# Second group's decay logs masked by an addition on GpSimd; the passage between the two mixers with its last norm in halves and diagonal matrices for four channel tiles

## The chip, the cores and the metric

The kernel is one program on one core of a Trainium2 chip. Its time is the device time of one execution in microseconds (us). The engines are TensorE (PE in the profile; PEld is its weight load), VectorE (DVE), ScalarE (ACT), GpSimd (POOL) and SyncE (SP), which issues most DMAs. Each engine takes its instructions in order; between engines only semaphores order the work. TensorE's clock is granted in two levels, 1.2 and 2.4 GHz; the profile gives the share of full speed.

## The reference

Two transformer-like blocks on a sequence of 512 rows with 1024 channels, float32, one after the other.

- First block: input projection, dilated window attention, a state-space scan (Mamba-2), output projection, and `x = layer_norm(alpha * x + out)`.
- Second block: its first part (a gated delta net) starts with `h = rms_norm(x) * (1 + scale) + shift`, then projects `h` with `w_in`, runs a causal convolution, and then a chunked recurrence over 16 heads of 128. The recurrence needs, for each head and each chunk of 128 rows, the matrix `exp(cs[l] - cs[j])` for `l >= j` and 0 for `l < j`, where `cs` is the running sum of the decay logs. An output projection, a gate, a residual and a last norm close the block.

For the change two things matter: the norm `x * rsqrt(mean(x * x) + 1e-6)` of the first block's output, and the mask that makes the decay matrix zero on one side of the diagonal.

## The kernel before, in words

Rows are kept as 4 row tiles of 128 (TT = 4), channels as 8 channel tiles of 128 (KT = 8). Every product in a projection is made of three float32r products of high and low parts (`three_products`, L121).

**End of the first block** (`rest_of_scan` of each engine in `scan_and_output`). For each row tile t VectorE adds the last half of the output projection (L1572), takes mean and variance (L1587, L1636), subtracts and scales (L1638), and multiplies and adds (L1643), which releases ScalarE. ScalarE squares the 1024 columns and sums them into `row_f[t]` (L1435), GpSimd turns the sum into the norm's factor by a multiply-add and a power (L1451, L1454). For t = 0 to 2 ScalarE then writes the scaled rows to `tok[:, t, 0:1024]` (L1440), which the second block calls `xn`. At the end all engines meet before the next block of instructions starts (the profile names this L407).

**Start of the second block** (`second_mixer`). VectorE scales row tile 3 into `xn` (L2907, semaphore `xn_ok`). TensorE turns `xn` channel tile by channel tile (`turn_x`, L2041): four transposes, one for each row tile, give one PSUM bank. Channel tiles 0 to 3 are turned first; tile 4 + kk is turned just ahead of the first product with index kk of the input projection, so tile 4 stands ahead of the very first product. For each turned tile ScalarE makes the high part (L2505) and VectorE the low part (L2914, L2917; `low_ok`), which the products wait for.

**Decay matrices.** `steps[:, j]` holds the running sums of heads 2j and 2j+1 (128 x 1024 values). GpSimd subtracts each row's own sum (`log_decay_steps`, L2787), VectorE takes the maximum with `beyond`, which is 1e30 on the side to be masked and 0 elsewhere (`clip`, L2940), ScalarE takes exp(-steps) (`exps`, L2540). This is done four times for group i = 0 in the convolution, and four times for group i = 1 while group 0's recurrence runs.

**The recurrence** (`chunk_part` and `chunk_products`). For each group i, each j (two heads) and each of four chunks c, TensorE, VectorE and ScalarE hand small products to each other; `fill(n)`, n = 0 to 15, puts other work between the links. In group 0 VectorE's clips for group 1 are such fills, at (j, n) = (0, 5), (0, 14), (2, 14), and the fourth stands at the end of the group. ScalarE's exps for group 1 are fills at (1, 2), (2, 2), (3, 6), and the fourth stands behind `squares(1, 0)`. GpSimd's order in group 0 is: a weight split `out_rest(0)`, `log_decay_steps(1, 0)` and `(1, 1)`; at j = 1 the gating of head pair 0 (`gate_heads`, `norm_factor`, `finish`), `log_decay_steps(1, 2)`, `out_rest(1)`; at j = 2 the gating of pair 1; at j = 3 that of pair 2 and `log_decay_steps(1, 3)`; then `begin(1)`, `out_rest(2)` and the gating of pair 3.

## Time and profile before

| | us |
|---|---|
| median of 3 runs | 1032.76 |
| lowest and highest | 1031.65, 1033.18 |
| profiled execution, its own time | 1038.04 |
| its span, first to last instruction | 1036.1 |

The profile is of one execution. A line of the timeline gives start, duration, engine, line of the kernel, operation, output and inputs, shape and count, and in brackets how long the engine sat idle before and what ended that. In a table of stretches each engine has its busy time and, in parentheses, its instructions; behind them stand the granted clock as a share of full speed, the DMA share and GB/s.

### The profile page before, as it was taken

To read this page: it belongs to the slowest core of one execution; us is meant where nothing else is said; L and a number is where in the kernel's file an instruction comes from. 1 tells how busy PE (TensorE), PEld (TensorE's weight loads), DVE (VectorE), ACT (ScalarE), POOL (GpSimd) and SP (SyncE) were. 2 spreads that over 40 slices of the span, in tenths; PEclk is the share of its full clock that TensorE was granted. 3 is DMA by queue.
4 is the path that set the end of the run, shared out by engine and by line. 5 is a ranking of instruction groups with operands and counts; after the bars stand their busy time and mean duration, and the time that the engine had idled before them with its cause. 6 is when DMAs were issued, how large, how long until landed. Compare 5 with 4: busy or idle time off the path is not lost. (4 is left out here: it accounts for less than half of the span.)

```text
span 1036.1 us, 14695 instructions
## 1 busy us (share of the span) xinstructions
PE 1009.2 (97%) x5678; PEld 817.8 (79%) x5678; DVE 645.3 (62%) x1075; ACT 432.6 (42%) x875; POOL 194.0 (19%) x166
## 2 busy tenths in 40 slices
PE   8999999999999999999999999999999898999997
PEld 5888888888776677788878888888888788878886
DVE  4254566622237778767836866686497778967726
ACT  4222323423258863342524343455423556135432
POOL 0011000000001253100100001201103456114692
PEclk9999999999999999999999999999999999989999
DMA  9267634232414262142414346544333223133402
GB/s 320 81 224 258 229 113 151 82 122 82 154 41 113 78 204 91 62 142 82 167 59 146 122 160 229 181 139 144 104 143 123 63 81 103 44 119 100 167 2 81
DMA packets 60820, 132.25 MB, mean 128 GB/s; under 512 B 6096, under 2 KB 6480, under 8 KB 60624
## 3 DMA queue, kind: packets, MB, share of 16 engines
q1 hardware_dynamic: 58304, 118.67, 34.0%
q0 software_dynamic: 2304, 12.58, 3.4%
q8 instruction: 45, 0.74, 0.3%
q14 instruction: 23, 0.19, 0.1%
q10 hardware_dynamic: 144, 0.07, 0.0%
HBM read 117.09 MB, written 14.22 MB: 127 GB/s over the span
## 5 line engine op out<-in xcount | busy, mean ns | idle before, releaser
L289 DVE TENSOR_TENSOR w_lo<-raw,w_hi 128x2048 fp32r<-128x2048 f32 x56 | 132.0, 2356 | 211.6 <-ACT w_hi L285 195.7
L285 ACT ACTIVATE w_hi<-raw 128x2048 fp32r<-128x2048 f32 x51 | 97.4, 1912 | 194.8 <-PE projections_ps L125 156.9
L123 PE MATMUL projections_ps<-projections_x_hi,w_hi 128*128 128x512 f32 x208 | 81.1, 390 | 0.4 <-ACTq L649 0.4
L125 PE MATMUL projections_ps<-projections_x_hi,w_lo 128*128 128x512 f32 x208 | 80.9, 389 | 0.0
L124 PE MATMUL projections_ps<-projections_x_lo,w_hi 128*128 128x512 f32 x208 | 80.9, 389 | 0.0
L123 PE MATMUL projections_ps<-w_hi,projections_x_hi 128*128 128x512 f32 x192 | 74.9, 390 | 0.0
L125 PE MATMUL projections_ps<-w_hi,projections_x_lo 128*128 128x512 f32 x192 | 74.7, 389 | 0.0
L124 PE MATMUL projections_ps<-w_lo,projections_x_hi 128*128 128x512 f32 x192 | 74.7, 389 | 0.0
L246 DVE SCALAR_TENSOR_TENSOR resid<-resid,mixer_cw 128x512 f32<-128x512 f32 x96 | 64.9, 746 | 0.0
L123 PE MATMUL projections_ps<-w_hi,output_m_hi 128*128 128x512 f32 x128 | 51.2, 400 | 1.8 <-DVE resid L1572 0.8
L750 POOL TENSOR_TENSOR tok<-tok,attention_recip 128x512 f32<-128x512 f32 x8 | 8.3, 1042 | 229.9 <-DVE attention_recip L839 229.9
L123 PE MATMUL mixer_ps<-mixer_ha_hi,w_hi 128*128 128x512 f32 x128 | 50.5, 394 | 0.4 <-ACTq L2517 0.4
L227 ACT ACTIVATE mixer_ring<-resid 128x512 f32<-128x512 f32 x32 | 20.3, 635 | 71.9 <-DVE resid L246 71.4
L125 PE MATMUL projections_ps<-w_hi,output_m_lo 128*128 128x512 f32 x128 | 49.9, 390 | 0.0
L124 PE MATMUL projections_ps<-w_lo,output_m_hi 128*128 128x512 f32 x128 | 49.9, 390 | 0.0
L125 PE MATMUL mixer_ps<-mixer_ha_hi,w_lo 128*128 128x512 f32 x128 | 49.9, 390 | 0.0
L124 PE MATMUL mixer_ps<-mixer_ha_lo,w_hi 128*128 128x512 f32 x128 | 49.9, 389 | 0.0
L124 PE MATMUL mixer_ps<-mixer_hb_lo,w_hi 128*128 128x512 f32 x128 | 49.8, 389 | 0.0
L125 PE MATMUL mixer_ps<-mixer_hb_hi,w_lo 128*128 128x512 f32 x128 | 49.8, 389 | 0.0
L123 PE MATMUL mixer_ps<-mixer_hb_hi,w_hi 128*128 128x512 f32 x128 | 49.8, 389 | 0.0
L123 PE MATMUL mixer_ps<-w_hi,mixer_ha_hi 128*128 128x512 f32 (+1 forms) x116 | 46.9, 405 | 1.9 <-ACT tok L2528 0.9
L123 PEld LDWEIGHTS projections_ps<-projections_x_hi,w_hi 128*128 128x128 f32 x208 | 39.1, 188 | 8.5 <-ACTq L649 0.5
(371 smaller groups left out, 2421.5 us busy)
## 6 DMA issues: line engine op xcount, KB each, us to landing
raw<-in_w_in SPq DMA_DIRECT2D x26, 1024.0 KB, 5.0
raw<-in_gdn_w_in SPq DMA_DIRECT2D x24, 1024.0 KB, 5.1
tok<-in_ada_w POOLq DMA_DIRECT2D x16, 768.0 KB, 6.3
raw<-in_w_out SPq DMA_DIRECT2D x8, 1024.0 KB, 5.0
qkv_kept<-mixer_ring SPq DMA_DIRECT2D x8, 1024.0 KB, 4.2
mixer_st<-qkv_kept SPq DMA_DIRECT2D x32, 256.0 KB, 2.9
raw<-in_gdn_w_out SPq DMA_DIRECT2D x7, 1024.0 KB, 5.6
resid<-in_att_bias SPq DMA_DIRECT2D x16, 256.0 KB, 2.7
```

The lines of the kernel that those rows point to most:

```text
L123: nc.tensor.matmul(out, w_hi, x_hi, start=first, stop=False, skip_group_check=True)
L124: nc.tensor.matmul(out, w_hi, x_lo, start=False, stop=False, skip_group_check=True)
L125: return nc.tensor.matmul(out, w_lo, x_hi, start=False, stop=last, skip_group_check=True)
L227: ins = nc.scalar.activation(dst[:, e, :], self.acc[:, e % 2, :], ACT.Silu)
L246: ins = nc.vector.scalar_tensor_tensor(out=acc, in0=src, scalar=tap, in1=acc, op0=ALU.mult, op1=ALU.add)
L285: self.nc.scalar.activation(self.hi[s][:], self.raw[s][:], ACT.Copy).then_inc(self.hi_ready, 1)
L289: engine.tensor_tensor(self.lo[s][:], self.raw[s][:], self.hi[s][:], ALU.subtract)\
L750: nc.gpsimd.tensor_tensor(gate, gate, recip[:, p % 2].unsqueeze(3).broadcast_to([P, TT, 2, HD]), ALU.mult)\
```

## The change

In the passage: VectorE's last instruction for row tile 3 and ScalarE's square are cut into two halves of 512 columns; the two sums go to `row_f` and `att_f`, the square is scaled by 1/32 beforehand, and GpSimd adds the epsilon to the first half's sum, then the second sum, then takes the power. For row tiles 2 and 3 the scaled rows are not written at once. Instead the 128 x 128 diagonal matrix of the row factors is (ScalarE for tile 2, VectorE for tile 3), and TensorE multiplies the unscaled rows with it for channel tiles 0 to 3, in place of transposes. ScalarE writes the scaled rows of both tiles after the fourth high part, and `turn_x` waits for them from channel tile 4 on.

In group 1's decay matrices: GpSimd adds `beyond` behind each subtraction, VectorE's four clips of that group go; `log_decay_steps(1, 3)` moves from j = 3 to j = 2.

```diff
+        PARTS_OF = [(slice(0, D_MODEL),)] * (TT - 1) + [(slice(0, COLS), slice(COLS, D_MODEL))]
...
-                    act.wait_ge(normed, t + 1)
-                    act.wait_ge(sum_ok, 2 * TT + t)
-                    nc.scalar.activation(junk[:], resid[:, t, :], ACT.Square, accum_out=row_f[:, t:t + 1])\
-                        .then_inc(sum_ok, 1)
+                    for n, cols in enumerate(PARTS_OF[t]):
+                        act.wait_ge(normed, t + n + 1)
+                        act.wait_ge(sum_ok, 2 * TT + t + n)
+                        nc.scalar.activation(junk[:, cols], resid[:, t, cols], ACT.Square, scale=D_MODEL ** -0.5,
+                                             accum_out=(row_f, att_f)[n][:, t:t + 1]).then_inc(sum_ok, 1)
                     if t < TT - 1:
 
                         act.wait_ge(factor_ok, ROW_FACTOR[t])
-                        nc.scalar.activation(tok[:, t, 0:D_MODEL], resid[:, t, :], ACT.Copy, scale=row_f[:, t:t + 1])
+                        if t == TT - 2:
+                            nc.scalar.activation(tok[:, t, 0:P], ident, ACT.Copy, scale=row_f[:, t:t + 1])
+                        else:
+                            nc.scalar.activation(tok[:, t, 0:D_MODEL], resid[:, t, :], ACT.Copy, scale=row_f[:, t:t + 1])
...
             def last_factor(t):
+                nonlocal steps
                 pool.wait_ge(sum_ok, 2 * TT + t + 1)
-                rsqrt(row_f[:, t:t + 1], row_f[:, t:t + 1], 1.0 / D_MODEL, EPS2)
+                pool.wait_ge(pool_step, steps)
+                row = row_f[:, t:t + 1]
+                nc.gpsimd.tensor_scalar(row, row, 1.0, EPS2, ALU.mult, ALU.add).then_inc(pool_step, 1)
+                steps += 1
+                pool.wait_ge(pool_step, steps)
+                if t == TT - 1:
+
+                    pool.wait_ge(sum_ok, 2 * TT + t + 2)
+                    nc.gpsimd.tensor_tensor(row, row, att_f[:, t:t + 1], ALU.add).then_inc(pool_step, 1)
+                    steps += 1
+                    pool.wait_ge(pool_step, steps)
+                nc.gpsimd.tensor_tensor(row, row, half_neg[:, 0:1], ALU.pow).then_inc(factor_ok, 1)
...
-                    nc.vector.scalar_tensor_tensor(out=resid[:, t, :], in0=resid[:, t, :], scalar=ln_f[:, t:t + 1],
-                                                   in1=row_b[:], op0=ALU.mult, op1=ALU.add).then_inc(normed, 1)
+                    for cols in PARTS_OF[t]:
+                        nc.vector.scalar_tensor_tensor(out=resid[:, t, cols], in0=resid[:, t, cols], scalar=ln_f[:, t:t + 1],
+                                                       in1=row_b[:, cols], op0=ALU.mult, op1=ALU.add).then_inc(normed, 1)
...
             def turn_x(e, tiles=range(TT)):
                 if e >= 4:
                     pe.wait_ge(h_ok, e - 3)
+                    pe.wait_ge(xn_ok, 3)
                 for t in tiles:
-                    tr = nc.tensor.transpose(ps[:, 4 + e % 4, t * P:(t + 1) * P], xn[:, t, e * P:(e + 1) * P], ident)
+                    out = ps[:, 4 + e % 4, t * P:(t + 1) * P]
+                    if t < TT - 2 or e >= 4:
+                        tr = nc.tensor.transpose(out, xn[:, t, e * P:(e + 1) * P], ident)
+                    else:
+                        tr = nc.tensor.matmul(out, resid[:, t, e * P:(e + 1) * P], xn[:, t, 0:P], start=True, stop=True)
...
             for e in range(KT):
+                if e == 4:
+                    for t in (TT - 2, TT - 1):
+                        nc.scalar.activation(xn[:, t, :], resid[:, t, :], ACT.Copy, scale=row_f[:, t:t + 1]).then_inc(xn_ok, 1)
                 if e == 5:
                     w.round(act, 1, 0)
...
                 nc.gpsimd.tensor_tensor(rows, rows, here, ALU.subtract).then_inc(steps_ok, 1)
+                if i:
+                    pool.wait_ge(steps_ok, at(i, 1, j, 1))
+                    nc.gpsimd.tensor_tensor(steps[:, j], steps[:, j], beyond[:].unsqueeze(1).broadcast_to([P, 8, P]), ALU.add)\
+                        .then_inc(clipped, 1)
...
-                    if i == 0 and j in (1, 3):
-                        log_decay_steps(1, 2 + j // 2)
+                    if i == 0 and j in (1, 2):
+                        log_decay_steps(1, 1 + j)
...
-            nc.vector.tensor_scalar(xn[:, TT - 1, :], resid[:, TT - 1, :], row_f[:, TT - 1:TT], None, ALU.mult).then_inc(xn_ok, 1)
+            nc.vector.tensor_scalar(xn[:, TT - 1, 0:P], ident, row_f[:, TT - 1:TT], None, ALU.mult).then_inc(xn_ok, 1)
...
-                        if i == 0 and (j, n) in CLIPS_AT:
-                            clip(1, CLIPS_AT.index((j, n)))
...
-                if i == 0:
-                    clip(1, HB - 1)
```

## Rows read from the trace of the kernel before

**Rows 1.** The page's first part: busy us, share of the span, instructions.

```profile
PE 1009.2 (97%) x5678; PEld 817.8 (79%) x5678; DVE 645.3 (62%) x1075; ACT 432.6 (42%) x875; POOL 194.0 (19%) x166
```

**Rows 2.** Who TensorE waited for from 503 us on: in all, times, longest.

```profile
PE mixer_ps L2041 <- PEq L407: 2.3, 1, 2.3
PE mixer_ps L2278 <- ACT mixer_qt L2650: 1.9, 1, 1.9
```

**Rows 3.** Timeline of the passage's start, VectorE, ScalarE, GpSimd, 498 to 503 us.

```profile
498.64 1.29 DVE L1643 SCALAR_TENSOR_TENSOR resid<-resid,output_ln_f,output_row_b 128x1024 f32<-128x1024 f32 x1
...
499.07 1.15 ACT L1440 ACTIVATE tok<-resid,row_f 128x1024 f32<-128x1024 f32 x1 [2.11 <-POOL row_f L1454]
...
501.62 0.55 POOL L1454 TENSOR_TENSOR row_f<-row_f,output_half_neg 128x1 f32<-128x1 f32 x1
...
502.90 0.75 DVE L2907 TENSOR_SCALAR tok<-resid,row_f 128x1024 f32<-128x1024 f32 x1 [1.55 <-PEq L407]
```

**Rows 4.** Timeline of the passage's end, TensorE, ScalarE, VectorE, 503 to 507 us.

```profile
503.09 4.07 PE L2041 MATMUL mixer_ps<-masks,tok 128*128 128x128 f32 x20 [2.27 <-PEq L407]
506.92 0.48 PE L123 MATMUL mixer_ps<-mixer_ha_hi,w_hi 128*128 128x512 f32 x1
...
504.75 2.78 ACT L2505 ACTIVATE mixer_ha_hi<-mixer_ps,modc,gain 128x512 fp32r<-128x512 f32 x4 [3.49 <-PE mixer_ps L2041]
...
506.34 0.48 DVE L2917 TENSOR_SCALAR mixer_ha_lo<-mixer_space,modc 128x512 fp32r<-128x512 f32 x1
```

**Rows 5.** Stretches of the passage and of 820.6 us, with the granted clock.

```profile
503.20:506.60 3.40, 3.40 (x17) 3.20 (x17) 2.60 (x4) 1.85 (x3) 0.00 (x0) 0.50 0.90 347
506.92:519.40 12.48, 12.48 (x63) 10.27 (x62) 10.56 (x16) 5.73 (x7) 0.00 (x0) 1.00 0.72 243
...
820.40:820.80 0.40, 0.40 (x6) 0.40 (x5) 0.08 (x1) 0.03 (x1) 0.40 (x1) 0.83 0.00 0
```

**Rows 6.** Timeline of TensorE, float32 products of 128 columns, at half and at full clock.

```profile
822.93 1.06 PE L2264 MATMUL mixer_ps<-mixer_R,mixer_space 128*128 128x128 f32 x4
...
871.22 1.95 PE L2171 MATMUL mixer_ps<-mixer_st 128*128 128x128 f32 x16
```

**Rows 7.** Instructions of one line: count, ns least, median, most, first and last start, shape.

```profile
L246 DVE SCALAR_TENSOR_TENSOR resid<-resid,mixer_cw x96: 742/746/749, 541.8 to 707.1; 128x512 f32<-128x512 f32 x96
L2767 ACT ACTIVATE mixer_ktok<-resid x7: 633/635/638, 1014.3 to 1026.6; 128x512 f32<-128x512 f32 x7
...
L2940 DVE TENSOR_TENSOR mixer_steps<-mixer_steps,mixer_beyond x8: 1206/1218/2079, 684.3 to 863.1; 128x1024 f32<-128x1024 f32 x8
L2787 POOL TENSOR_TENSOR mixer_steps<-mixer_steps,mixer_logs x8: 1912/1916/1921, 641.1 to 852.4; 128x1024 f32<-128x1024 f32 x8
```

**Rows 8.** Timeline of TensorE in group 0: second and third chunk of j = 0 and 2.

```profile
799.71 0.68 PE L2247 MATMUL mixer_ps<-mixer_S,mixer_st 128*128 128x128 f32 x4
803.85 0.75 PE L2247 MATMUL mixer_ps<-mixer_S,mixer_st 128*128 128x128 f32 x4 [0.36 <-DVE mixer_S L3098]
...
833.16 0.71 PE L2247 MATMUL mixer_ps<-mixer_S,mixer_st 128*128 128x128 f32 x4
836.81 0.69 PE L2247 MATMUL mixer_ps<-mixer_S,mixer_st 128*128 128x128 f32 x4
```

**Rows 9.** Timeline between the groups, VectorE and GpSimd, 863 to 868 us.

```profile
863.08 2.08 DVE L2940 TENSOR_TENSOR mixer_steps<-mixer_steps,mixer_beyond 128x1024 f32<-128x1024 f32 x1
865.71 1.23 DVE L2986 TENSOR_TENSOR resid<-mixer_ps,mixer_steps 128x1024 f32<-128x1024 f32 x1
867.99 0.68 DVE L2976 COPY mixer_ktok<-mixer_ps 128x512 f32<-128x512 f32 x1
...
864.04 1.18 POOL L2791 TENSOR_TENSOR mixer_ms<-mixer_sums,mixer_qe 128x8 f32<-128x8 f32 x1
```

**Rows 10.** The same work in group 0 and in group 1, as stretches.

```profile
787.97:799.71 11.74, 11.67 (x202) 9.14 (x200) 5.06 (x13) 6.00 (x16) 8.31 (x3) 1.00 0.38 135
912.98:929.62 16.64, 15.68 (x202) 12.75 (x200) 7.78 (x15) 7.71 (x17) 4.54 (x1) 0.70 0.28 99
```

More of the change, by code:

```diff
@@ L1894, in second_mixer @@
         TURNS_AT = {3: (0, 1), 4: (2, 3), 7: (4, 5), 8: (6, 7)}
-        CLIPS_AT = [(0, 5), (0, 14), (2, 14)]
         EXPS_AT = [(1, 2), (2, 2), (3, 6)]
@@ L2936, in select, with clip @@
                 nc.vector.tensor_scalar(bsel[:].rearrange("p h c -> p c h"), beta[:, :, heads], -1.0, None, ALU.mult).then_inc(sel_ok, 1)
-            def clip(i, j):
-                dve.wait_ge(steps_ok, at(i, 1, j, 1))
+            def clip(j):
+                dve.wait_ge(steps_ok, j + 1)
                 nc.vector.tensor_tensor(steps[:, j], steps[:, j], beyond[:].unsqueeze(1).broadcast_to([P, 8, P]), ALU.max)\
@@ L2962, in _ @@
                     for j in range(HB):
-                        clip(0, j)
+                        clip(j)
             def select_decays(i):
```

## The prediction

> **What bounds the kernel now.** I read the page's busy times first: TensorE is busy for 1009.2 us, 97% of the span, VectorE for 62%, GpSimd for 19% [rows 1]. So an edit moves the time only by moving TensorE's own work or one of its few stops. The list of who TensorE waited for names them: the largest from 503 us on is 2.3 us ahead of the turns L2041, put down to the meeting of the engines (L407), then 1.9 us behind ScalarE's `qt` in the recurrence [rows 2]. The change touches the first. Its clips lie in the stretch of the second.
>
> Then the timeline of the passage. The chain is: VectorE's L1643 from 498.64 to 499.93, ScalarE's square, GpSimd's power from 501.62 to 502.17 [rows 3], the meeting, the first turn at 503.09 [rows 4]. From there ScalarE's high parts run back to back from 504.75 (four in 2.78 us, so one each 0.66 us and 0.79 us for one alone), VectorE ends the first low part at 506.82, and the first product starts at 506.92 [rows 4]. The stretches add the clock: TensorE stood still for 2.27 us up to 503.09, and from 503.20 to 506.60 it was granted half speed (1.2 GHz), then full again [rows 5]. That half clock cost little, because in it TensorE only turns tiles ahead of ScalarE.
>
> I bring all sums to the profiled execution: 1036.1 us of span, 1038.04 us for the execution. The median shown is 1032.76 us, 5.3 us less; I put the difference on the median. Two results are the same for this kernel when they differ by less than 0.2%, 2.1 us.
>
> **The norm in halves.** L1643 on 1024 columns takes 1.29 us; a 512-column instruction of this kind takes 0.746 us [rows 3, 7], so the halves end near 498.64 + 0.68 + 0.75 = 500.07, 0.14 us later than now (0.68 is 0.746 less the 0.07 us by which neighbours overlap). ScalarE's square of 512 columns takes 0.635 us [rows 7] against 1.05 for the whole (the four of L1435), and the first half's is done by then, since tile 2's scaling (1.15 us from 499.07 [rows 3]) shrinks to 128 columns. The sum is there 0.42 - 0.14, less a gap between the two squares, that is 0.2 to 0.3 us earlier. GpSimd then adds and takes the power, as many instructions as now. **-0.2 us**, bounds -0.4 and +0.2 (if the meeting waits for something else and the extra instructions cost).
>
> **The diagonals.** VectorE's 0.75 us for tile 3 [rows 3] shrinks to a 128-column instruction, but TensorE did not wait for it: it had six turns to do first. In their place come eight float32 products (tiles 2 and 3, channel tiles 0 to 3). The 20 turns in the passage took 4.07 us, 0.2 us each at half clock [rows 4]. Two float32 products of 128 columns took 1.06 us at half clock, and eight of them 1.95 us at full clock [rows 6]: 0.45 to 0.5 and 0.22 to 0.24 each. The bounds for a product in the new place are those two; I take 0.45, because the passage runs at half clock [rows 5]. From a start at 502.9: four turns and two products to 504.6, then the two of tile 3 to 505.1 and 505.5, channel tile 2 (two turns, two products, 1.3 us) to 506.8, channel tile 3, back at full clock, to 507.4. ScalarE's high parts follow: 505.3, 505.9, 507.0, 507.7, the last ending at 508.4.
>
> **The wait for `xn_ok`.** This is the term that decides. Channel tile 4 is turned ahead of the first product, and it now waits for the scaled rows of both tiles, which ScalarE writes after its fourth high part; it can't do so earlier, as they overwrite the diagonals that channel tile 3 still reads. Each is the instruction of L1440, 1.15 us [rows 3], 1.06 in a row: 508.4 + 1.06 + 1.15 = 510.6. TensorE's queue holds nothing else: every product of the projection stands behind that wait. The turn of tile 4 then takes 0.35 us at full clock or 0.85 at half, and the first product starts at 511.0 or 511.5 in place of 506.92 [rows 4]: +4.1 or +4.6 us. Nothing hides it. TensorE's later stops, of which the 1.9 us is the longest [rows 2], hang on work that TensorE itself started, so none of them takes up a delay, and the shift runs through to the end.
>
> **The clock behind it.** TensorE now stands still from 507.4 to 510.6, 3.2 us. After the stop of 2.27 us the clock fell at 503.2, after that of 1.9 us (818.1 to 820.0) it fell at 820.7 [rows 2, 5]. So a stop of 3.2 us brings half clock again, by those two near 2.4 to 2.6 us after its start, about 510, and the first one lasted 3.4 us [rows 5]. So first product at 511.5 (+4.6), and to 513.3 the products run at half speed: 1.8 us of them, of which 0.9 are lost. **+5.5 us**. Bounds of the whole: +2.0 (turns and products at full clock from the start: 502.9 + 8 x 0.09 + 8 x 0.24 = 505.5, high part to 506.3, scalings to 508.5, first product 508.9) and +7.2 (a second period of 3.4 us at half clock, 1.7 more).
>
> **The clips.** Four VectorE instructions go, 1.2 us each, the last 2.08 us [rows 7, 9]. What each is worth: (0, 5) stands ahead of the update of S that TensorE waits 0.36 us for; from second to third chunk TensorE takes 4.14 us in j = 0, where the clip is, and 3.65 us in j = 2, where it isn't [rows 8]. That is 0.49 us. (0, 14) and (2, 14) lie where TensorE has other work: the next links start as they do where no clip is, worth 0. The fourth, 863.08 to 865.16, holds up a copy that ScalarE's squares need, but VectorE's next product at 865.71 waits for TensorE's keys, and the copy that follows it (867.99) stays where it is [rows 9]; the chain of copy, squares and turns behind that gains 0.2 us of the 0.5 that TensorE waited for L2575. **-0.7 us**, bounds 0 and -2.1 (the fourth clip's full length).
>
> **The additions on GpSimd.** Not in the trace; nearest is L2787, the same shape, 1.92 us [rows 7], with an upper bound of 2.4 us from the gating of the same size. Queued behind: for (1, 0) and (1, 1), added by 800.3 us, nothing before the gating of pair 0 at 813.25. For (1, 2), `out_rest(1)` ends at 829.3 in place of 827.35, ahead of the next gating at 830.67, and its DMA `load_out(2)` moves 2 us, while its data are used by ScalarE at 849.6. For (1, 3), moved ahead of j = 3, subtraction and addition end at 841.3, before the gating of pair 2 at 846.15; `begin(1)` comes earlier. The exps need the results from 817, 833, 852 and 865 us on. **0**; if one addition came in front of a gating that TensorE's turn waits for, up to 1.9 us.
>
> One row speaks of VectorE and GpSimd together: the clip at 863.08 took 2.08 us, where the others take 1.2, and GpSimd's small L2791 beside it took 1.18 [rows 9]. In the Trainium skill, "GPSIMD Engine Reference", section 8, the two share their way into SBUF, with contention when a VectorE instruction has two SBUF inputs. By that rule the additions would slow such VectorE instructions beside them; the ones that I see there (794 to 800, 823 to 825, 839 to 841 us) read PSUM, so it would give 0, and moving the fourth clip takes such a meeting away.
>
> **Sum.** -0.2 + 5.5 - 0.7 = +4.6 us. 1032.76 + 4.6 = **1037.4 us**; for a profiled span 1040.7.
>
> **Rivals.**
>
> *The clock stays full* in and after the second stop. For it: only that no stop exactly like this is in the trace. Against it: both longer stops were followed by half clock. Then +4.1 - 0.9 = +3.2 us, 1036.0.
>
> *The passage is short*: the first fall of the clock doesn't come, as the stop before the turns gets 0.2 us shorter. Then +2.0 - 0.9 = +1.1 us, 1033.9, the same. Against it: 1.9 us was enough for a fall.
>
> *Not slower, by the stretch at 913 us.* The same 202 instructions of TensorE take 11.74 us in group 0 and 16.64 us in group 1, the latter at a mean clock of 0.70 and with 0.9 us of waiting [rows 10]. The 4.0 us that remain are the price of a clock that fell at 919.6. If the shift of all work by some 5 us, or the gain at 865 us, keeps it full there, the sum is +0.6 us, 1033.4. For it: the fall came in a stretch of small products with little margin, since group 0 keeps full clock in the same work. Against it: the three times before agree within 1.5 us, so the stretch seems to come out alike each time. It decides from a gain of 2.5 us there; faster by over 0.2% it becomes only with the passage at its lower bound too.
>
> *Worse*: a further period of half clock, in the passage or in group 0's start, which now runs full: +1.7 to +4, 1039.1 to 1041.4.
>
> *The change's clips cost*: GpSimd late in front of a gating, +1.9 us in place of 0: 1039.3. Against it the gaps worked out above.
>
> **How the numbers follow.** Forecast 0.60; clock full in the passage 0.09; short passage 0.06; stretch at 913 us gone 0.12; worse 0.08; GpSimd late 0.05. Slower: 0.60 + 0.09 + 0.08 + 0.05 = 0.82, less 0.02 for forecasts that come out under 2.1 us, 0.80. The same: short passage and most of the stretch, 0.15. Faster: 0.05. The likeliest's own range is +3.4 to +6.0 us, 1036.1 to 1038.8. The range reaches down to 1034.4 and up to 1039.8; what lies outside is the short passage, most of the lost stretch and the worst cases, about 0.2.
>
> **What would show it.** In the new trace: a second stop of TensorE of some 3 us ahead of the turn of channel tile 4, ended by ScalarE's scaling; two scalings of 1.15 us behind the fourth high part; half clock once more about 510 to 513 us; the first product near 511.5. The last GpSimd power ahead of the meeting ends near 502.0. In group 0's j = 0, 3.7 us from second to third chunk; VectorE without clips from 800 to 865 us; GpSimd's additions of 1.9 us, and no new wait for GpSimd. I am wrong if TensorE's stop ahead of tile 4 is under 1 us, or if the clock of the stretch of group 1 is 1.00.

## The result and the profile after

| | us |
|---|---|
| kernel before, median of 5 runs | 1032.76 (1031.65 to 1035.04) |
| kernel after, median of 5 runs | 1036.92 (1035.52 to 1037.31) |
| ratio after to before | 1.0036, 95% interval 1.0022 to 1.0050 |
| profiled execution of after: its time, its span | 1036.65, 1034.8 |

The change makes the kernel slower by 4.2 us. The forecast was 1037.4 us, so it was off by 0.5 us. Its steps are gone through below, and several of them missed by more than that.

The first line is the page's busy times of the kernel after. TensorE has eight instructions more than in [rows 1] (each of the eight float32 products counts as two), VectorE's busy time falls by the clips, GpSimd's rises by the additions. As before, only TensorE's 97% says where to look.

```profile
PE 1005.9 (97%) x5686; PEld 815.2 (79%) x5686; DVE 640.7 (62%) x1072; ACT 434.9 (42%) x879; POOL 202.6 (20%) x171
```

Who TensorE waited for from 500 us on (in all, times, longest). The answer to [rows 2] has a new head: 3.0 us for ScalarE's scaling of the rows. The two stops of before stand unchanged behind it. The last line, 1.7 us for ScalarE between the two groups, is no new time: before had 1.2 us at that place and 0.5 us for L2575 just ahead of it, which is gone.

```profile
PE mixer_ps L2061 <- ACT tok L2526: 3.0, 1, 3.0
PE mixer_ps L2061 <- PEq L407: 2.3, 1, 2.3
PE mixer_ps L2300 <- ACT mixer_qt L2675: 1.9, 1, 1.9
...
PE mixer_ps L2174 <- ACT mixer_ps L2600: 1.7, 1, 1.7
```

The timeline of the kernel after, the passage and then the recurrence, in order of time. Read it as the chain: VectorE's halves (L1661, two in 1.42 us), GpSimd's add, sum and power (L1495, L1501, L1504), the first turn at 503.50, the products with the last diagonals (L2063), the last high parts (L2530), the two scalings (L2526) to 510.87, the turn of channel tile 4 at 511.02, and the first product at 511.76, which was at 506.92 in [rows 4]. Everything in this execution runs 0.41 us later from before the change on (VectorE's subtraction L1655 starts at 497.66; the same one in the kernel before starts at 497.25), so the passage itself puts the first product 4.43 us later.

```profile
497.66 1.28 DVE L1655 SCALAR_TENSOR_TENSOR resid<-resid,output_mean_var,projections_ps 128x1024 f32<-128x1024 f32 x1
499.05 1.42 DVE L1661 SCALAR_TENSOR_TENSOR resid<-resid,output_ln_f,output_row_b 128x512 f32<-128x512 f32 x2
500.38 1.22 DVE L1664 TENSOR_TENSOR w_lo<-raw,w_hi 128x1024 fp32r<-128x1024 f32 x1
500.64 1.00 POOL L1495 TENSOR_SCALAR row_f<-row_f 128x1 f32<-128x1 f32 x1 [1.20 <-ACT output_junk L1437]
501.73 0.22 POOL L1501 TENSOR_TENSOR row_f<-row_f,att_f 128x1 f32<-128x1 f32 x1
502.03 0.55 POOL L1504 TENSOR_TENSOR row_f<-row_f,output_half_neg 128x1 f32<-128x1 f32 x1
503.50 0.41 PE L2061 MATMUL mixer_ps<-masks,tok 128*128 128x128 f32 x2 [2.27 <-PEq L407]
...
507.26 1.55 ACT L2530 ACTIVATE mixer_ha_hi<-mixer_ps,modc,gain 128x512 fp32r<-128x512 f32 x2 [0.26 <-PE mixer_ps L2063]
507.38 0.61 PE L2063 MATMUL mixer_ps<-tok,resid 128*128 128x128 f32 x4
508.70 2.17 ACT L2526 ACTIVATE tok<-resid,row_f 128x1024 f32<-128x1024 f32 x2
511.02 1.09 PE L2061 MATMUL mixer_ps<-masks,tok 128*128 128x128 f32 x4 [3.04 <-ACT tok L2526]
511.76 0.78 PE L123 MATMUL mixer_ps<-mixer_ha_hi,w_hi 128*128 128x512 f32 x1
...
805.67 0.68 PE L2269 MATMUL mixer_ps<-mixer_S,mixer_st 128*128 128x128 f32 x4
809.29 0.69 PE L2269 MATMUL mixer_ps<-mixer_S,mixer_st 128*128 128x128 f32 x4
```

The stretches of the same kernel with the granted clock (columns as in [rows 5]). TensorE does nothing from 507.99 to 511.02; then the clock is at 0.53 of full, that is at 1.2 GHz nearly throughout, to 514, and back at 2.4 GHz behind it. The product at 511.76 takes 0.78 us where the one of [rows 4] took 0.48.

```profile
503.70:507.10 3.40, 3.40 (x19) 3.40 (x18) 1.77 (x2) 1.45 (x2) 0.00 (x0) 0.53 0.93 363
507.99:511.02 3.03, 0.00 (x0) 0.03 (x1) 2.92 (x6) 2.89 (x4) 0.00 (x0) 0.95 0.95 264
510.50:514.00 3.50, 2.98 (x9) 2.57 (x10) 1.65 (x4) 2.23 (x3) 0.00 (x0) 0.53 0.82 308
514.00:516.00 2.00, 2.00 (x11) 1.61 (x10) 1.48 (x2) 0.73 (x1) 0.00 (x0) 0.97 0.00 0
```

**Where the time went, by marks.** To compare executions I cut each trace at six starts that every kernel has: VectorE's subtraction for row tile 3 (the start of the passage), the first transposes of group 0's values, TensorE's first product with S in j = 0 (the L2247 of [rows 8]), the first product of group 1's keys, the first transposes of group 1's values, and group 1's first product with S. Each number is the difference of two starts read from the timeline of TensorE or VectorE; "passage" runs from the first mark to the second and so holds the passage and the projection and convolution behind it, which are equal in all; "group 0" is most of group 0's recurrence, with the places of all clips but the last; the fifth is the stretch of [rows 10]. The last stretch, to the end of the span, is 106.4 to 106.5 us in every one.

| profiled execution | passage | start of group 0 | group 0 | keys | [rows 10] |
|---|---|---|---|---|---|
| before | 290.72 | 11.74 | 64.02 | 49.25 | 16.64 |
| before_again | 290.14 | 11.73 | 64.07 | 49.23 | 11.84 |
| after | 296.27 | 11.74 | 61.93 | 48.93 | 11.85 |
| after_again | 295.11 | 11.73 | 61.95 | 48.92 | 11.84 |
| only_passage | 296.24 | 11.73 | 62.52 | 49.27 | 11.85 |
| only_clips | 290.89 | 11.74 | 61.93 | 48.94 | 12.24 |
| only_halves | 290.55 | 11.74 | 64.01 | 49.24 | 12.72 |
| own_place | 290.74 | 11.73 | 61.95 | 48.92 | 11.84 |
| kept_busy | 294.36 | 11.73 | 61.94 | 48.93 | 11.85 |
| low_last | 297.06 | 11.73 | 63.25 | 48.93 | 11.84 |
| clip_later | 290.86 | 11.73 | 61.93 | 49.22 | 11.84 |
| exp_early | 290.13 | 11.73 | 59.86 | 48.94 | 12.66 |
| exp_early_v | 290.95 | 11.73 | 60.44 | 49.25 | 11.90 |
| best | 290.78 | 11.73 | 59.87 | 48.92 | 12.30 |

Of before against after: +5.55 in the passage, -2.09 in group 0, -0.32 in the keys, and -4.79 in the stretch of [rows 10]. The last has nothing to do with the change, as the next section shows.

### The profile page after: what moved, and what is told of

Its sections match the earlier page's. It is cut to its first block and busy times, and to the rows that moved or that the text cites. A ratio compares the mean times of both kernels' runs of the same rounds, so it can differ in the third digit from the quotient of the medians.

```text
span 1034.8 us, 14723 instructions
## 1 busy us (share of the span) xinstructions
PE 1005.9 (97%) x5686; PEld 815.2 (79%) x5686; DVE 640.7 (62%) x1072; ACT 434.9 (42%) x879; POOL 202.6 (20%) x171
## 5 line engine op out<-in xcount | busy, mean ns | idle before, releaser
L2812 POOL TENSOR_TENSOR mixer_steps<-mixer_steps,mixer_logs 128x1024 f32<-128x1024 f32 x8 | 15.2, 1916 | 161.5 <-DVE resid L246 161.5
```

Source lines behind the costliest of these rows:

```text
L2812: nc.gpsimd.tensor_tensor(rows, rows, here, ALU.subtract).then_inc(steps_ok, 1)
```

## Experiments

Theory A, the prediction's: the passage costs 5.5 us, through the stop ahead of channel tile 4 and the half clock behind it, and the clips give back 0.7. Its rivals were a different split between the two parts, a cost in the float32 products themselves, and a profile of before that is not typical. The labels are those of the table above. Line numbers of each kernel are its own.

**before_again.** No edit.

> The kernel before, unchanged. Theory: its profiled execution of 1038.04 us was an uncommon one, 5 us above the median because TensorE's clock stood at half in the stretch of group 1; this profile should show that stretch (from the transposes of group 1's first values to its second chunk) near 11.7 us at full clock and an execution near 1033 us. Rival: every profiled execution of the kernel before has the half clock there (16.6 us, 1038 us), and the changed kernel removed it. Ratio 1.000 by either.

Measured: 1033.03 us, ratio 1.0004 (0.9995 to 1.0013). Its profiled execution took 1032.25 us with a span of 1030.4. Its stretches, in the passage, in the recurrence of group 0, and over the work of [rows 10]:

```profile
502.80:504.70 1.90, 1.90 (x16) 1.69 (x16) 1.80 (x3) 0.90 (x2) 0.00 (x0) 1.00 0.72 264
820.00:822.00 2.00, 2.00 (x9) 1.71 (x8) 1.47 (x5) 0.00 (x0) 2.00 (x3) 0.50 0.00 0
912.34:924.00 11.66, 11.50 (x201) 8.96 (x199) 7.65 (x14) 7.44 (x17) 4.56 (x1) 1.00 0.39 129
```

The same kernel runs its turns at full clock here, where [rows 5] had 0.50, and the work of [rows 10] at full clock in 11.84 us, where the first profile took 16.64. So the first profile was of an uncommon execution, 5.3 us above the median, and it is 4.8 us longer in that one stretch. That is not the clock alone. In the first profile ScalarE's split of the output weights (L2634) waited longer for its DMA: it started 1.53 us behind the start of the stretch (914.51 against 912.98), in before_again 0.15 us ahead of it (911.97 against 912.12). ScalarE's work behind the split was late, and TensorE stopped for it; before_again has no stop there. The first two lines are of the first profile, the third is of before_again:

```profile
914.51 1.91 ACT L2634 ACTIVATE w_hi<-raw 128x2048 fp32r<-128x2048 f32 x1 [3.46 <-DMA raw<-in_gdn_w_out]
917.13 0.69 PE L2233 MATMUL mixer_ps<-mixer_Uc,mixer_tmp 32*32 32x32 f32 x32 [0.90 <-ACT mixer_tmp L2612]
```
```profile
911.97 1.92 ACT L2634 ACTIVATE w_hi<-raw 128x2048 fp32r<-128x2048 f32 x1 [1.77 <-DMA raw<-in_gdn_w_out]
```

The same stop, 0.81 and 0.75 us long, stands in only_halves and exp_early, where the clock stayed full and the stretch took 12.72 and 12.66 us; it is 0.33 us in only_clips and best. So of the 4.8 us some 0.9 are this stop and 3.9 the half clock that came behind it in the first profile alone. Half clock behind the stop of 1.9 us is there again. Against this profile the kernel after stands at +6.13 in the passage, -2.14 in group 0 and -0.30 in the keys; with 0.71 us that lie ahead of the change that is the 4.4 us between the spans, near the 4.2 of the medians.

**only_clips** and **only_passage.** The change taken apart: the first is the kernel before with the part of the change that concerns the decay matrices, the second the kernel after without that part.

```diff
 only_clips, on before
+                if i:
+                    pool.wait_ge(steps_ok, at(i, 1, j, 1))
+                    nc.gpsimd.tensor_tensor(steps[:, j], steps[:, j], beyond[:].unsqueeze(1).broadcast_to([P, 8, P]), ALU.add)\
+                        .then_inc(clipped, 1)
...
-                    if i == 0 and j in (1, 3):
-                        log_decay_steps(1, 2 + j // 2)
+                    if i == 0 and j in (1, 2):
+                        log_decay_steps(1, 1 + j)
...
-                        if i == 0 and (j, n) in CLIPS_AT:
-                            clip(1, CLIPS_AT.index((j, n)))
...
-                if i == 0:
-                    clip(1, HB - 1)
```

> Only the second group's additions on GpSimd in place of VectorE's clips, the passage as before. Theory: 0.5 us from the clip at (0, 5) and 0.3 us between the groups, so -0.8 us (ratio 0.9992), and the step from second to third chunk 3.6 us. Rival: the half clock at 820 us goes too, for good, -2.3 us (0.9978). Rival: the additions hold something up and it is 0 or slower.

> Only the passage (norm in halves, diagonals, the wait for the scaled rows), VectorE's clips as before. Theory: a stop of 3.0 us ahead of the turn of channel tile 4 and half clock behind it, +5.5 us, ratio 1.0053, some 0.8 us slower than the whole change. Rival: the clips cost, and the passage alone has the whole +4.2 us (1.0040) or less.

Measured: only_clips 1031.82 us, ratio 0.9991 (0.9982 to 1.0000); only_passage 1037.70 us, ratio 1.0051 (1.0038 to 1.0065). In medians against the 1033.01 us of the kernel before in the same comparison: -1.2 and +4.7, which add up to +3.5, against +4.2 and +3.9 of the two runs of the whole change. So the passage is the whole loss and the clips a small gain. The table says how small without the clock's part: between only_passage and after, both at full clock in group 0, lie 0.59 us in group 0 and 0.34 us in the keys. The half clock behind the stop of 1.9 us is absent in the profile of only_clips, but also in that of only_passage, which has the clips; whether the clips bear on it stays open. In only_passage the stop is as in the kernel after:

```profile
PE mixer_ps L2062 <- ACT tok L2527: 3.0, 1, 3.0
```

**own_place.** Is it the wait or the diagonal products that cost? The kernel after, with the diagonals in a place that the scaled rows don't overwrite, so that VectorE can write the scaled rows at once and nothing waits for channel tile 3.

```diff
-                            nc.scalar.activation(tok[:, t, 0:P], ident, ACT.Copy, scale=row_f[:, t:t + 1])
+                            nc.scalar.activation(tok[:, t, D_MODEL:D_MODEL + P], ident, ACT.Copy, scale=row_f[:, t:t + 1])
...
-                if e == 4:
-                    for t in (TT - 2, TT - 1):
-                        nc.scalar.activation(xn[:, t, :], resid[:, t, :], ACT.Copy, scale=row_f[:, t:t + 1]).then_inc(xn_ok, 1)
...
+            for t in (TT - 1, TT - 2):
+                nc.vector.tensor_scalar(xn[:, t, :], resid[:, t, :], row_f[:, t:t + 1], None, ALU.mult).then_inc(xn_ok, 1)
```

> The change, but the diagonals of tiles 2 and 3 have a place of their own, and VectorE writes the scaled rows of both right after the diagonal, so that no engine waits for ScalarE's two scalings. Theory: the stop ahead of channel tile 4 goes; what stays is the eight float32 products at half clock, first product 0.6 to 1.2 us later than before, and the clips' 0.8 us back: ratio 0.999 to 1.001. Rival: the products themselves or the half clock in the turns are the cost, and the ratio stays at 1.003 or above.

Measured: 1032.84 us, ratio 0.9997 (0.9988 to 1.0006). Its timeline at the turn of channel tile 4, and its stretch over the first turns and products:

```profile
506.82 0.63 PE L2061 MATMUL mixer_ps<-masks,tok 128*128 128x128 f32 x4 [0.64 <-DVE mixer_space L2942]
507.20 0.48 PE L123 MATMUL mixer_ps<-mixer_ha_hi,w_hi 128*128 128x512 f32 x1
```
```profile
503.30:506.80 3.50, 2.85 (x24) 2.70 (x25) 3.46 (x6) 2.13 (x4) 0.00 (x0) 1.00 0.86 332
```

The stop of 3 us is gone (0.64 us are left, for VectorE), and the passage takes 290.74 us. All eight products with the diagonals are still there. So nearly all of the loss hangs on the wait, but not quite all. The turns ran at full clock in this execution, so it is to be held against before_again, which had them at full clock too: the passage is 0.60 us longer, and the first product starts 9.70 us behind the subtraction in place of 8.99, within the expected 0.6 to 1.2 us later. Of the 0.71 us, 0.3 are there when ScalarE's first high part starts, behind the products; the rest is behind VectorE, which here still splits weights (to 505.90) while that high part lies ready. In the medians own_place is 1.0 us slower than only_clips, with intervals that overlap.

**kept_busy.** What part of it is the clock? The kernel after, with twelve products of constants into an unused bank in the stop.

```diff
+                        if s == 0 and kk == 0:
+                            for _ in range(12):
+                                nc.tensor.matmul(ps[:, 0, 0:P], ident, ones, start=True, stop=True)
                         if s == 0:
                             turn_x(4 + kk).then_inc(h_turned, 1)
```

> The change, with 12 idle float32 products of 128 columns (into a PSUM bank that is overwritten afterwards) in TensorE's queue during the stop ahead of channel tile 4. Theory: the stop itself stays (3.0 us without useful work), but the clock stays full, so the half clock of 510.7 to 514.1 goes: first product 0.4 us earlier, the next turn 1.5 us earlier than in the change, ratio 1.0027 to before. Rival: the clock falls regardless, and the idle products only add; ratio 1.004 or more.

Measured: 1035.46 us, ratio 1.0014 (0.9999 to 1.0029). That is 1.5 us below the median of after, and 1.9 us when each is taken against the kernel before of its own comparison; the intervals of the two ratios overlap a little, so the marks have to carry the reading. Its timeline, then its stretches:

```profile
506.89 3.29 PE L2086 MATMUL mixer_ps<-masks 128*128 128x128 f32 x24
510.14 0.63 PE L2061 MATMUL mixer_ps<-masks,tok 128*128 128x128 f32 x4
510.52 0.48 PE L123 MATMUL mixer_ps<-mixer_ha_hi,w_hi 128*128 128x512 f32 x1
```
```profile
506.50:510.00 3.50, 3.50 (x27) 3.49 (x26) 3.37 (x6) 2.99 (x4) 0.00 (x0) 0.81 0.98 305
510.00:513.00 3.00, 3.00 (x17) 2.47 (x16) 1.24 (x2) 2.20 (x2) 0.00 (x0) 1.00 0.94 352
```

With TensorE at work in the stop the clock is full behind it, and the passage is 1.91 us shorter than in the kernel after (294.36 against 296.27). Not all of that is the added work. The clock fell later in the first turns of this execution, and the turn of channel tile 4 starts 12.96 us behind the subtraction in place of 13.36; these 0.40 us lie ahead of it. From that turn on it is 1.51 us: 0.36 us up to the first product (the turn takes 0.63 in place of 1.09), the rest by products at full speed. The added work is useless and yet gains 1.5 us. It does not make up the wait.

**low_last.** One row of the kernel after was odd: GpSimd's multiply-add of 128 x 1 values (L1495) took 1.00 us beside VectorE's L1664, which reads two tiles. Here L1664 is moved two small instructions later.

```diff
-                dve.wait_ge(early_hi, 1)
-                nc.vector.tensor_tensor(w.lo[0][:, 0:2, :], raw[0][:, 0:2, :], w.hi[0][:, 0:2, :], ALU.subtract)
                 ...
+                dve.wait_ge(early_hi, 1)
+                nc.vector.tensor_tensor(w.lo[0][:, 0:2, :], raw[0][:, 0:2, :], w.hi[0][:, 0:2, :], ALU.subtract)
```

> The change, with VectorE's low part L1664 (two inputs from SBUF) behind the two small ones that make the gain. Theory: GpSimd's multiply-add of the first half took 1.00 us in place of 0.19 because it ran beside that instruction; now it takes 0.19 us, and the last power ahead of the meeting starts 0.2 to 0.3 us earlier against VectorE's L1655 than in the change (4.37 us after its start there). Rival: it takes 1.00 us for its own reasons, as the first of the changed sequence.

Measured: one run, 1037.77 us, so its time has no interval and only the trace is read. The timeline of GpSimd and VectorE in its passage:

```profile
499.58 0.19 POOL L1495 TENSOR_SCALAR row_f<-row_f 128x1 f32<-128x1 f32 x1 [1.19 <-ACT output_junk L1437]
500.50 1.22 DVE L1669 TENSOR_TENSOR w_lo<-raw,w_hi 128x1024 fp32r<-128x1024 f32 x1
500.72 1.40 POOL L1504 TENSOR_TENSOR row_f<-row_f,output_half_neg 128x1 f32<-128x1 f32 x1
```

The multiply-add takes 0.19 us now, and the power starts 4.12 us behind the subtraction, 0.25 us earlier than in after, both as expected. But the same VectorE instruction now lies beside the power, which takes 1.40 us where it took 0.55. So the slowing goes with the meeting and not with the operation: the edit moved it from one link of the chain to another and gained nothing (the passage took 297.06 us, 296.27 in after). In the Trainium skill, "GPSIMD Engine Reference", section 8, the two engines share their way into SBUF, and a VectorE instruction with two SBUF inputs contends. The traces agree for this instruction, and put 0.8 us on a small GpSimd instruction here. They don't show it for every VectorE instruction with two SBUF inputs. The power of row tile 2 in the kernel after runs to 499.45, while VectorE's L1661 (inputs `resid` and `row_b`) starts at 499.05, and neither loses by it: the power takes its 0.55 us, and the two halves of L1661 take 1.42 us, as two of 0.75 us each that overlap a little:

```profile
498.90 0.55 POOL L1504 TENSOR_TENSOR row_f<-row_f,output_half_neg 128x1 f32<-128x1 f32 x1
```

**only_halves.** The kernel before with only the norm in halves (the `PARTS_OF` lines and `last_factor` of the change).

> The kernel before with only the last norm in halves. Theory: the halves bring 0.3 us at the second sum, and GpSimd's multiply-add, stretched beside VectorE's L1646-type instruction, takes them back: ratio 1.000, last power ahead of the meeting starting 4.3 to 4.4 us after VectorE's subtraction of row tile 3. Rival: it is 0.3 us faster, and the diagonals were what ate it.

Measured: 1033.66 us, ratio 1.0001 (0.9992 to 1.0010). From the subtraction's start to the start of the last power it takes 4.80 us (497.07 to 501.87), where the kernel before takes 4.37 (497.25 to 501.62 [rows 3]) and after 4.37 too (497.66 to 502.03). The expected 4.3 to 4.4 was missed, and the multiply-add is stretched only to 0.32 us, as it starts 0.28 us before VectorE's low part ends: row tile 2's scaling still writes all 1024 columns here and stands ahead of the squares on ScalarE. The later start cost the kernel nothing that its median shows. The halves alone are worth 0.

**after_again.** No edit to the kernel after.

> The changed kernel again, on the chip of the three others. Theory: the stop of 3.0 us and half clock after it are there again, ratio 1.004 (1.0022 to 1.005 as the first time). Rival: the phase of the clock makes the change anything from 1.002 to 1.006 by chance.

Measured: 1037.19 us, ratio 1.0033 (1.0022 to 1.0044). Its timeline and a stretch at the stop:

```profile
510.35 1.09 PE L2061 MATMUL mixer_ps<-masks,tok 128*128 128x128 f32 x4 [3.49 <-ACT tok L2526]
```
```profile
510.00:512.00 2.00, 1.65 (x6) 1.58 (x7) 0.94 (x2) 0.73 (x2) 0.00 (x0) 0.50 0.96 302
```

The turns ran at full clock here, so TensorE was done with them sooner and its stop was longer, 3.49 us; the passage took 295.11 us, 1.2 less than in the first profile of after. Half clock behind the stop came again.

**clip_later, exp_early, exp_early_v, best.** Is there a version that beats both? The 1.9 us stop [rows 2] is ScalarE's. In the timeline of ScalarE in the kernel before, a table load and the exp of group 1 stand ahead of the `qt` that TensorE waits for:

```profile
816.99 1.28 ACT L2540 ACT_TABLE_LOAD   x1
818.28 1.06 ACT L2540 ACTIVATE mixer_steps<-mixer_steps 128x1024 f32<-128x1024 f32 x1
819.25 0.61 ACT L2650 ACTIVATE mixer_qt<-mixer_ps,mixer_dsel 128x128 f32<-128x128 f32 x2
```

clip_later is the kernel before with the first clip at a fill where VectorE has room. exp_early is only_clips with the first exp ahead, at (0, 6). exp_early_v is the kernel before with that edit alone. best is exp_early with row tile 3 scaled in two parts, channel tile 0 turned whole first, and the turn of tile 4 + kk moved behind the first products.

```diff
 clip_later, on before
-        CLIPS_AT = [(0, 5), (0, 14), (2, 14)]
+        CLIPS_AT = [(0, 14), (0, 15), (2, 14)]
 exp_early on only_clips, exp_early_v on before
-        EXPS_AT = [(1, 2), (2, 2), (3, 6)]
+        EXPS_AT = [(0, 6), (2, 2), (3, 6)]
 best, on exp_early
-                        if s == 0:
-                            turn_x(4 + kk).then_inc(h_turned, 1)
 ...
+                    if e == 2 and s == 0:
+                        turn_x(4 + kk).then_inc(h_turned, 1)
```

> The kernel before, with all four clips still on VectorE, but the first at (0, 14) and the second at (0, 15) in place of (0, 5) and (0, 14). Theory: only the clip at (0, 5) stood in the way; the step from second to third chunk falls from 4.14 to 3.65 us, and the time by 0.5 us less whatever the second clip costs at (0, 15), at most 0.5: ratio 0.9995 to 1.000. Rival: the clips cost nothing where they stand, and nothing moves in that step.

> The additions on GpSimd with the passage as before, and ScalarE's first exp of group 1, which loads a table (1.28 us), at (0, 6) in place of (1, 2). Theory: TensorE's stop of 1.92 us behind qt goes, since ScalarE idles 3 us there and GpSimd has added by then: 1.9 us less than only the additions, some 2.7 us less than before, ratio 0.9973. Rival: the exp then waits for GpSimd's addition or delays the next qt, and the stop only moves; ratio 0.999.

> The kernel before, clips on VectorE where they were, only ScalarE's first exp of group 1 with its table load at (0, 6) in place of (1, 2). Theory: the stop of 1.92 us goes, and the half clock that in some executions follows it; the clip at (0, 5) still costs its 0.5 us, and as it ends later than GpSimd's addition the exp may hold qt up by up to 0.8 us: 1.5 to 3.5 us less than before, ratio 0.9965 to 0.9985. Rival: without GpSimd's additions the exp comes too late and the stop moves to j = 0 in full, ratio 0.999 or more.

> The additions on GpSimd and the early exp, and in the passage, in place of the change's edits, only this: VectorE scales row tile 3 in two parts (128 columns, then 896), TensorE finishes the turn of channel tile 0 first, and turns channel tile 4 + kk amid the products of kk in place of ahead of them. Theory: ScalarE's first high part starts some 0.4 us earlier and the first product 0.3 to 0.7 us earlier, on top of the gain of the early exp alone (4.5 us under before): ratio 0.994 or a little less. Rival: the turns at half clock set the first product anyway, nothing more than the early exp.

Measured: clip_later 1030.54 us, ratio 0.9975 (0.9960 to 0.9989); exp_early 1028.64, 0.9943 (0.9921 to 0.9966); exp_early_v 1029.16, 0.9957 (0.9944 to 0.9970); best 1029.03, 0.9961 (0.9948 to 0.9974). ScalarE's timeline in exp_early:

```profile
801.51 1.28 ACT L2540 ACT_TABLE_LOAD   x1
802.80 1.06 ACT L2540 ACTIVATE mixer_steps<-mixer_steps 128x1024 f32<-128x1024 f32 x1
804.03 0.62 ACT L2650 ACTIVATE mixer_qt<-mixer_ps,mixer_dsel 128x128 f32<-128x128 f32 x2 [0.17 <-PE mixer_ps L2250]
```

Load and exp lie where ScalarE has nothing else to do: the `qt` behind them still waits 0.17 us for TensorE. The stop is gone, and with it group 0 takes 59.86 us: 2.07 less than in only_clips, 4.21 less than in before_again. The 4.21 are 1.92 of stop, 1.5 of half clock behind it (64.02 against 62.52 in only_passage, which has the same clips and the same stop at full clock), 0.59 of clips, and 0.2 unassigned. With 0.29 in the keys that makes 4.5, the distance of the medians (1033.15 to 1028.64). The two spans lie only 3.3 us apart, since exp_early's profile has the stop for the late DMA in the stretch of [rows 10] (12.66 us against 11.84). exp_early came out better than expected; the expectation counted the stop and not the half clock behind it, and that half clock explains it as far as these two profiles go. exp_early_v (0.9957, expected 0.9965 to 0.9985) and clip_later came out better than expected too. In clip_later's trace the step that the clip had stretched takes 3.61 us (799.09 to 802.70), and the stop for `qt` is shorter:

```profile
799.09 0.68 PE L2247 MATMUL mixer_ps<-mixer_S,mixer_st 128*128 128x128 f32 x4
802.70 0.69 PE L2247 MATMUL mixer_ps<-mixer_S,mixer_st 128*128 128x128 f32 x4
...
813.49 0.70 PE L2269 MATMUL mixer_ps<-mixer_we,mixer_ktok 128*128 128x256 f32 x2 [0.91 <-DVE mixer_we L3084]
818.80 0.68 PE L2278 MATMUL mixer_ps<-mixer_w_sb,mixer_ring 128*128 128x128 f32 x4 [0.94 <-ACT mixer_qt L2650]
```

What was one stop of 1.92 us is two of 0.9, and no half clock follows them (61.93 us for group 0). As that half clock is also absent in some profiles of kernels with the full stop, one profile doesn't show how much of clip_later's 2.6 us is the clock. best adds nothing to exp_early, against its expectation of 0.994. Its turns ran at half clock, and its first product comes 9.21 us after the subtraction, where the kernel before has 9.67 at half clock and 8.99 at full. But the turn of channel tile 4 now stands behind that product, and the passage takes 290.78 us, as in the kernel before (290.72). exp_early, with GpSimd's additions but without the new passage, beats both kernels. exp_early_v lies within its interval, so most of the gain is the early exp; its group 0 takes 0.58 us more, as much as the clips cost above.

## Why the prediction came out as it did

The forecast of +4.6 us against +4.2 measured rests on its two large terms, the wait and the half clock behind it, and both were there. That it came within 0.5 us is in part luck: the two profiles of after differ by 1.2 us in the passage, by the clock of the turns. Apart, the parts measured +4.7 and -1.2 us in medians, where the forecast had +5.3 and -0.7. Step by step:

- **The wait for `xn_ok`: as predicted.** The stop ahead of channel tile 4 measured 3.04 us (forecast 3.2). The two scalings ended at 510.87 and the first product started at 511.76, or 510.46 and 511.35 with the 0.41 us taken off that this execution was late from the start (forecast 510.6 and 511.5). own_place showed that it is the wait: without it the passage costs 0.6 us in the profiles, in place of 5 to 6.
- **The half clock behind it: as predicted in both profiles of after,** in only_passage and low_last too; 0.53 of full speed in 510.5 to 514. The sum had 0.5 us for the slow turn and 0.9 for the products, 1.4 together. kept_busy measures 1.5 us from the turn of channel tile 4 on.
- **The passage as a whole: 5.5 us predicted.** The two profiles of after stand 5.0 to 6.1 us above before_again, and the first profiles of both, which had the same clock in the turns, 5.55 apart.
- **The diagonal products at half clock: as predicted where the clock was half.** The three of 504.45 to 505.93 in after took 0.49 us each (forecast 0.45). That the clock would be half there was a wrong reading (below, the falls of the clock).
- **The norm in halves: mis-sized.** -0.2 us was forecast; the last power starts 4.37 us after the subtraction in both kernels, so it is 0. The gain in the squares was there, and it was lost because the earlier sum puts GpSimd's first instruction beside VectorE's L1664, where it takes 1.00 us in place of 0.19. In low_last, where it takes 0.19, the power does start 0.25 us earlier. The prediction weighed that meeting for the additions only, and not for the instruction on the chain.
- **The clips: mis-sized slightly.** -0.7 forecast, -0.93 measured between only_passage and after: 0.59 in group 0 (0.49 forecast; the step takes 3.62 us in after, 805.67 to 809.29, and 4.14 in [rows 8]) and 0.34 in the keys (0.2 forecast). only_clips gained 1.2 us in medians, with an interval from 0 to 1.9.
- **That a stop of 1.9 or 2.3 us is enough for a fall of the clock: failed.** It was read from one execution. Behind the stop of 2.3 us the turns ran at full clock to their end in before_again, own_place, exp_early and after_again. Behind the stop of 1.92 us the clock fell in before, before_again, only_halves and low_last (63.25 to 64.07 us for group 0), and not in after, after_again, only_clips, only_passage, own_place and kept_busy. Where it doesn't fall group 0 is 1.3 to 1.5 us shorter, and the prediction had no term for that. The rival of the short passage rested on the same reading. Why the fall comes in one execution and not in the next stays open. It came in three of the four profiles with the clip at (0, 5) and in one of the six without it; ten single profiles don't show whether the clip has a part in it.
- **The 5.3 us between the profiled execution and the median: failed.** The prediction put them on the median and forecast a span of 1040.7; it was 1034.8. 4.8 us of them lay in the stretch of [rows 10]: a stop of TensorE of 0.9 us, behind a DMA that landed late, and half clock behind it, 3.9 us. That half clock came in one profile of fourteen. It is uncommon but not unique: three of the 23 executions of the kernel before in one comparison took 1038.2 to 1038.9 us, at a mean granted clock of 0.988 to 0.991 where the others had 0.995 to 0.997. They have no trace, so that it was the same stretch is likely and not shown. The rival "not slower, by the stretch at 913 us" took that as a part of the kernel that the change might remove. It was right that the clock would be full there, and wrong that this would make the kernel less slow, since a median execution doesn't have it. The prediction's own sign of error, a clock of 1.00 in that stretch, came out, and the forecast held all the same. The sum held because it was a difference of terms in one stretch each, none of which touched that one.
- **The additions on GpSimd: no cost, as predicted, with a wrong duration.** They take 2.35 us each (1.92 estimated, bound 2.4), by the groups of the trace of after, and no wait for GpSimd is new. The clip's 2.08 us [rows 9] were put down to the small L2791 beside it. But GpSimd's L2806, 2.40 us from 861.68, was running when the clip started at 863.08, and the clip ended 1.08 us behind it; L2791 started while the clip ran and took 1.18 us itself. In after, without the clip, the same small instruction takes 0.20 us, so the meeting that the prediction saw there is gone, as it said.

```profile
L2815 POOL TENSOR_TENSOR mixer_steps<-mixer_steps,mixer_beyond x4: 2346/2354/2358, 800.7 to 843.3; 128x1024 f32<-128x1024 f32 x4
```

## What to carry to other kernels

A wait that is put ahead of the first product of a stage was paid in full here, since TensorE bounds the kernel and had nothing else in its queue; if such a wait exists because two uses share a place, give one of them its own place, as own_place did, whose ratio is 0.0039 (4 us) below that of the change. A second profile of the unchanged kernel, or a look at how far the profiled execution lies from the median, comes before any reading of the clock in a stretch. The cheapest gain lay elsewhere: on the engine that TensorE waits for, put the long instruction and its table load where that engine idles (4.1 us in exp_early_v, one entry of a list changed).

## What the hardware showed that was not expected

- GpSimd's instructions on 128 x 1 values, 0.19 and 0.55 us alone, took 1.00 and 1.40 us when they started while one VectorE tensor_tensor of 1.22 us with two inputs in SBUF ran. VectorE's own duration was 1.22 us in both of these traces. The other way round, the clip that started while a GpSimd instruction of 2.40 us ran took 2.08 us in place of 1.21.
- The clock after equal stops differs from execution to execution of one kernel. Of TensorE's stops, those of 3.0 us and more ahead of channel tile 4 were followed by 1.2 GHz in all four profiles that have them; that of 1.92 us in four of ten; one of 2.72 us (only_halves) was followed by turns at full clock.
- Twelve products of constants in a stop of 3 us took 1.5 us off the work behind it, since the clock stayed full.
- A weight DMA that landed some 1.7 us late, seen from the work beside it, cost a stop of 0.9 us in one execution, and 3.9 us more by the half clock that came behind it.
